# Earlier expert selections for the first token tile, and three-pass table sums for every second late key

**Profile.** One profiled execution on the slowest core, in us unless ns is written; L12 is line 12 of the kernel. 1 busy time (PEld: TensorE's weight loads), 2 busy tenths in 40 slices (PEclk: granted clock), 3 DMA queues, 4 the chain that ended last, 5 costly groups with the idle time before them and its releaser, 6 DMA issues.

```text
span 1716.4 us, 18701 instructions
## 1 busy us (share of the span) xinstructions
PE 1638.7 (95%) x6876; PEld 1154.5 (67%) x6876; DVE 1134.7 (66%) x2464; ACT 221.7 (13%) x486; POOL 606.7 (35%) x536
## 2 busy tenths in 40 slices
PE   8999999989999889999999888999999999999997
PEld 7788877986655575788887666666666666444443
DVE  4442157130277789999976998888676686755655
ACT  2201024101121102211111221110010010000000
POOL 2000000000047663544562322575554545544330
PEclk9999999999999999999999999999999999999999
DMA  8514200673379997998997778999999999999993
GB/s 308 193 56 150 95 19 1 236 253 129 115 276 395 412 358 257 340 383 331 387 388 268 215 215 284 407 409 409 410 410 410 410 406 410 410 409 409 401 399 124
DMA packets 153670, 510.53 MB, mean 297 GB/s; under 512 B 14519, under 2 KB 41144, under 8 KB 144964
## 3 DMA queue, kind: packets, MB, share of 16 engines
q0 software_dynamic: 74672, 271.55, 41.0%
q1 hardware_dynamic: 78908, 237.79, 37.3%
HBM read 497.71 MB, written 16.29 MB: 299 GB/s over the span
## 4 chain that ended last, share of the span: by engine, by line
PE 85%; DMA 7%; DVE 6%; issue 1%; ACT 1%; SPq 0%; ACTq 0%
PE ps L728 84%; DMA arena<-in_u_cols_dram 4%; DVE arena L1574 1%; DMA arena<-in_w_mem_kv_dram 1%; PE ps L740 1%; DVE arena L1578 1%; DVE arena L1655 1%; DMA arena<-in_w_in_dram 1%; DVE hotg L1578 1%; DVE arena L1589 1%; DMA arena<-in_v_tab_dram 1%; DVE arena L1266 0%; DVE arena L1263 0%; ACT arena L1029 0%; DVE hT_low L1315 0%
## 5 line engine op out<-in xcount | busy, mean ns | idle before, releaser
L728 PE MATMUL ps<-arena 128*128 128x256 f32 (+6 forms) x5752 | 1453.1, 414 | 43.8 <-issue 10.6
L728 PEld LDWEIGHTS ps<-arena 128*128 128x128 f32 (+2 forms) x5752 | 995.4, 188 | 489.9 <-issue 284.1
L690 POOL DMA_INDIRECT arena<-in_u_tab_dram,experts x256 | 306.2, 1196 | 700.6 <-DVE dots L1589 359.6
L1615 DVE SCALAR_TENSOR_TENSOR arena<-arena,coef 128x1024 f32<-128x1024 f32 x240 | 309.2, 1288 | 115.1 <-DMA arena<-in_v_tab_dram,experts 114.3
L1589 DVE CUSTOM_DVE_ANT_0 arena<-arena 128x1024 f32<-128x1024 f32 x256 | 312.8, 1224 | 103.8 <-DMA arena<-in_u_tab_dram,experts 103.4
L702 POOL DMA_INDIRECT arena<-in_v_tab_dram,experts x256 | 290.1, 1133 | 190.1 <-DVE arena L1615 131.1
L1029 ACT ACTIVATE arena<-ps 128x256 f32<-128x256 f32 (+2 forms) x204 | 85.0, 420 | 670.7 <-PE ps L728 637.0
L1029 ACT ACTIVATE arena<-ps,bT 128x128 f32<-128x128 f32 (+2 forms) x68 | 36.4, 537 | 303.1 <-PE ps L728 303.0
L728 PE MATMUL ps<-hT_low,w_high 128*128 128x512 f32 x160 | 62.7, 392 | 1.1 <-DVE hT_low L1315 1.1
L1433 DVE TENSOR_TENSOR arena<-arena,ps 128x128 f32<-128x128 f32 (+1 forms) x32 | 13.3, 416 | 76.2 <-PE ps L728 64.8
L728 PE MATMUL ps<-hT_high,w_low 128*128 128x512 f32 x160 | 62.3, 389 | 0.0
(11 more groups left out here) (136 smaller groups left out, 699.3 us busy)
## 6 DMA issues: line engine op xcount, KB each, us to landing
arena<-in_u_cols_dram SPq DMA_DIRECT2D x128, 512.0 KB, 6.8
arena<-in_v_tab_dram SPq DMA_DIRECT2D x128, 512.0 KB, 6.8
arena<-in_w_in_dram SPq DMA_DIRECT2D x37, 1024.0 KB, 5.5
arena<-in_w_o_dram SPq DMA_DIRECT2D x8, 1024.0 KB, 7.8
arena<-in_w_pq_dram SPq DMA_DIRECT2D x8, 1024.0 KB, 5.5
gates_kept<-arena SPq DMA_DIRECT2D x16, 512.0 KB, 3.8
arena<-gates_kept SPq DMA_DIRECT2D x8, 1024.0 KB, 10.2
beta_copies<-beta_rows SPq DMA_DIRECT2D x1, 4608.0 KB
```

The lines of the kernel that those rows point to most:

```text
L690: nc.gpsimd.indirect_dma_start(out=u_ring[:, n % ROWS, :], out_offset=None, in_=u_tab[0], in_offset=bass.IndirectOffsetOnAxis(ap=experts[: ...
L728: return nc.tensor.matmul(dst, lhsT, rhs, start=start, stop=stop, skip_group_check=True)
L1615: nc.vector.scalar_tensor_tensor(out=y_acc, in0=row, scalar=by, in1=y_acc, op0=ALU.mult, op1=ALU.add).then_inc(v_used, 1)
```

**Timings so far.**

- median of the timed runs: 1724.05 us
- the profiled execution, its time and its span: 1718.19 us, 1716.4 us
- PE busy: 1638.7 us (95%)
- DVE busy: 1134.7 us (66%)
- ACT busy: 221.7 us (13%)
- POOL busy: 606.7 us (35%)
- DMA: 510.53 MB, mean 297 GB/s
- chain that ended last: PE 85%, DMA 7%, DVE 6%

**Task.**

```python
h = layer_norm(ALPHA * h + merged @ w_o, ln_g, ln_b)         # first norm
q = (xt @ w_pq).reshape(n_tok, 8, 2, 64)
s1, s2 = scores of the two halves of q against 128 sub-keys each
v1, i1 = lax.top_k(s1, 16); v2, i2 = lax.top_k(s2, 16)
sc, ic = lax.top_k(v1[..., :, None] + v2[..., None, :], 16)  # selection
experts = e1 * 128 + e2
gate = softmax(sc)
act = gelu(einsum('tkd,td->tk', u_tab[experts], xt))
y = einsum('tk,tkd->td', gate * act, v_tab[experts])
out = layer_norm(ALPHA * h + y, ln2_g, ln2_b)
```

**Modification.** Every second key from 71 to 123 (27 keys, `FAST`) is summed from rounded parts. ScalarE copies the value rows and the gated activations to a rounded 32-bit format (`high_parts`), VectorE subtracts these from the originals (`low_parts`), and TensorE adds three products, high with low, high with high, low with high, in place of one f32 product.

Tile 0's first four selection steps are made directly behind its norm, ahead of the units of tiles 1 to 3, where two steps stood between the units. Only two units (before: eight) stand ahead of tile 0's queries in TensorE's order. Pairs in the tail go from 50 to 62, beside the dots from 44 to 42, in the first 64 keys of sums from 100 to 92, in the last 64 from 59 to 57.

```diff
-YO_PAIRS, TAIL_PAIRS = 40, 50
-TOP_PAIRS = 44
+YO_PAIRS, TAIL_PAIRS = 52, 62
+TOP_PAIRS = 42
-V_PAIRS = (100, PAIRS_IN - TAIL_PAIRS - NORM_PAIRS - TOP_PAIRS - REST_PAIRS - sum(X_PAIRS) - 100)
+V_PAIRS = (92, PAIRS_IN - TAIL_PAIRS - NORM_PAIRS - TOP_PAIRS - REST_PAIRS - sum(X_PAIRS) - 92)
+FAST = range(71, KEYS - LAST, 2)
+HIGH_AHEAD, LOW_AHEAD = 3, 2
+LATE_LAG = 6
-FIRST_TOPS = 6
-TOP_PAIR = {6: 2, 51: 4, 74: 6, 122: 8, 134: 10, 166: 12, 198: 14}
+FIRST_STEPS = 4
+TOP_PAIR = {40: 4, 80: 6, 108: 8, 134: 10, 166: 12, 198: 14}
-DOTS_UNTIL = 13
+DOTS_UNTIL = 7
-EARLY_NEXT = 8
+EARLY_NEXT = 2
...
 def tail_pairs(n):
     if n < YO_UNITS:
         if n < DOTS_UNTIL:
-            return max(0, LAG * (n - FIRST_TOPS) // (DOTS_UNTIL - FIRST_TOPS))
-        return min(YO_PAIRS, LAG + (YO_PAIRS - LAG) * (n - DOTS_UNTIL) // (YO_UNITS - 2 - DOTS_UNTIL))
+            return LAG * (n + 1) // DOTS_UNTIL
+        return min(YO_PAIRS, LAG + (YO_PAIRS - LAG) * (n + 1 - DOTS_UNTIL) // (YO_UNITS - 2 - DOTS_UNTIL))
...
+        v_high = parts_at("v_high", 178, 8, 2)
+        v_low = parts_at("v_low", 144, 24, 2 * TAB_RING)
+        a_high = parts_at("a_high", 100, 4, 4)
+        a_low = parts_at("a_low", 170, 4, 4)
...
 (TensorE, table_sums)
+                if e in FAST:
+                    pe.wait_ge(v_low_ready, 2 * (FAST.index(e) + 1))
+                    (v_h, v_l), (a_h, a_l) = v_parts(e), a_parts(e)
+                    for r in range(GT):
+                        toks = slice(r * P, (r + 1) * P)
+                        for half in range(2):
+                            cols = slice(half * 512, (half + 1) * 512)
+                            for a, v in ((a_h, v_l), (a_h, v_h), (a_l, v_h)):
+                                last = mm(y_ps[:, r, cols], a[:, toks], v[:, cols], False, False)
+                    last.then_inc(vt_used, 1)
+                    return
...
 (ScalarE)
+            def high_parts(e):
+                f, (j, turn, _) = FAST.index(e), v_turn(e)
+                sca.wait_ge(vt_landed[j], 16 * (turn + 1))
+                if f >= 2:
+                    sca.wait_ge(vt_used, FAST[f - 2] + 1)
+                nc.scalar.activation(v_parts(e)[0], v_place(e), ACT.Copy).then_inc(v_high_ready, 1)
+                sca.wait_ge(regated, (e - CW) // GRP + 1)
+                nc.scalar.activation(a_parts(e)[0], acts[:, act_slot(e), :], ACT.Copy).then_inc(v_high_ready, 1)
...
-                    after_pairs(v_pairs(c, max(0, i - ACT_LAG)), v_pairs(c, max(0, i + 1 - ACT_LAG)))
-                after_pairs(v_pairs(c, CW - ACT_LAG), v_pairs(c, CW))
+                    lag = LATE_LAG if c else ACT_LAG
+                    if c * CW + i + HIGH_AHEAD in FAST and c:
+                        high_parts(c * CW + i + HIGH_AHEAD)
+                    after_pairs(v_pairs(c, max(0, i - lag)), v_pairs(c, max(0, i + 1 - lag)))
+                after_pairs(v_pairs(c, CW - lag), v_pairs(c, CW))
...
 (VectorE)
+            def low_parts(e):
+                f = FAST.index(e)
+                (v_h, v_l), (a_h, a_l) = v_parts(e), a_parts(e)
+                dve.wait_ge(v_high_ready, 2 * (f + 1))
+                nc.vector.tensor_tensor(v_l, v_place(e), v_h.bitcast(F32), ALU.subtract).then_inc(v_low_ready, 1)
+                mine = acts[:, act_slot(e), :]
+                nc.vector.tensor_tensor(a_l, mine, a_h.bitcast(F32), ALU.subtract).then_inc(v_low_ready, 1)
...
             first_norm(0)
+            for s in range(0, FIRST_STEPS, STEP_PAIR):
+                top_halves(s)
+                top_pairs(s)
             for n, key in enumerate([key for key in dve_tail if key[1] == 1]):
                 tail_unit(key)
-                if n == FIRST_TOPS - 2:
-                    top_halves(0)
-                if n == FIRST_TOPS:
-                    top_pairs(0)
                 pairs(tail_pairs(n - 1) if n else 0, tail_pairs(n))
...
-            pairs(v_pairs(1, 0), v_pairs(1, CW))
+            for i in range(CW):
+                if CW + i + LOW_AHEAD in FAST:
+                    low_parts(CW + i + LOW_AHEAD)
+                pairs(v_pairs(1, i), v_pairs(1, i + 1))
```

More of the change, by code:

```diff
@@ L486, in build @@
         out_ready, out_stored = sem("out_ready"), sem("out_stored")
+        v_high_ready, v_low_ready = sem("v_high_ready"), sem("v_low_ready")
         y_full = sem("y_full")
@@ L531, in v_place, with v_parts, a_parts @@
             return vt_ring[:, j, :] if j < TAB_RING else ut_ring[:, j - TAB_RING].rearrange("p k e -> p (k e)")
+        def v_parts(e):
+            j = v_turn(e)[0]
+            return v_high[:, FAST.index(e) % 2, :], v_low[:, j + TAB_RING if j < TAB_RING else j - TAB_RING, :]
+        def a_parts(e):
+            return a_high[:, FAST.index(e) % 4, :], a_low[:, FAST.index(e) % 4, :]
         def act_slot(e):
@@ L1175, in _ @@
                 elif key[1] == 1:
-                    if n == FIRST_TOPS:
-                        for s in range(2):
+                    if n == 1:
+                        for s in range(FIRST_STEPS):
                             gates_of(s)
-                    if n >= FIRST_TOPS + 2:
+                    if n >= 3:
                         after_pairs(tail_pairs(n - 3), tail_pairs(n - 2))
```

**Outcome.** Faster: a run takes 1.0% less time than it did.

The changed kernel took 1706.69 us, the median of 5 runs (1703.91 to 1711.3), against 1724.05 us before, the median of 5 (1720.79 to 1727.91): a ratio of 0.9896, 95% interval 0.987 to 0.9921. The profiled execution took 1703.91 us, its span was 1702.1 us.

What follows compares the result with a forecast made beforehand. It took the last stage, from about 1050 us, to be bound by TensorE nearly alone, with the DMA engines just as full. Rounded sums save 20.5 us and the tail loses 4: 1724 - 20.5 + 4 = about 1707 us, range 1696 to 1720.

Steps and rivals of the forecast that it cites:

- a loss of 4 us in the tail: Tail before 640 us: twelve more pairs and one more selection cost 4 us, earlier gather starts paying for most.
- a gain of 20.5 us from the rounded sums: Last 64 keys: twelve rounded products replace four f32 products, 2.71 for 3.47 us a key; 27 keys save 20.5 us.
- It just fits: Last 64 keys: 80 MB of transfers, 196 us at 409 GB/s, keep up with TensorE's about 201 us.
- its milder way to the other side: Last 64 keys: fast keys wait for VectorE's low parts, queued behind late gathers; no size or chance of its own.

**Why the time was right and the sum behind it wrong.**

The prediction said 1707 us, and 1706.69 us were measured. It reached this by two terms, a loss of 4 us in the tail and a gain of 20.5 us from the rounded sums. Both were wrong, and that they cancelled was luck.

**The main cause.** The time comes from the new order in the tail and the pairs moved there, not from the rounded sums. With the rounded sums taken out of the change the kernel took 0.9888 of the time before; the whole change took 0.9896. With the rounded sums alone on the old schedule it took 1.0006. With the new order alone, no pair moved and the later selections at their old places, it took 0.9923 (0.99 to 0.9947): about 70% of the gain. The rest, 0.9923 to 0.9888, goes with the ten moved pairs and the new places of three later selections, which no run takes apart; the two intervals overlap, but the traces point the same way: from the start of the sums to the end the stage took 667.3 us with 59 pairs in its second half and 661.0 us with 57 and eight fewer in the first.

**The first step that failed: the tail, put at a loss of 4 us, gained.** The prediction priced it by the DMA, which had no room at 580 us, and took the earlier start of the gathers for no more than a refund. The TensorE time that it saw lost there, 7 us from 580 to 600 us, held the answer: TensorE waited 7.37 us before the output products until VectorE had merged the last branch, behind three pairs with late rows; in another execution of the old order 11.24 us. With the selections right behind the first norm, the pairs start some 47 us earlier (the first dot product at 431 us, 478 us before), none stands ahead of the last merge, and the wait is 1.28 us. The 192 output products behind it took 43.41 us before and 41.68 us in the changed kernel: the granted clock from 580 to 600 us was 0.83 on average before, part of the stretch at the lower of TensorE's two levels (1.2 and 2.4 GHz), after TensorE had stood still, and 1.00 after the change. In the traces the stage of table sums began at 1044.5 us in the changed kernel, against 1050.7 and 1062.5 us in the two traces of the old order. The wait and the quicker products make 7.8 us; the order alone was worth 13.7 us in the medians (1730.56 to 1716.82 us).

**The rounded sums, put at 20.5 us, gained nothing that can be told from zero.** Their arithmetic price was right: the trace shows f32 products of two records at 0.434 us each and rounded ones 0.23 us apart, 3.47 us a key against about 2.7. The Trainium skill, in FP8 and Floating Point Precision, section TensorE Precision Notes, says that a true FP32 product takes four passes through the array; the trace roughly agrees, 0.868 us against 0.23 for one rounded product of the same shape, 3.8 times as long. TensorE's last sums did end earlier, at 1684.9 us in the changed kernel and 1694.3 us without the rounded parts, but the span shrank by 4 us only, because VectorE came to the last norms at 1683.8 us and no longer ahead of TensorE.

**The second step that failed** is "It just fits", the overlap of transfers and sums in the last 64 keys. The prediction compared 196 us of transfers with 201 us of products and took the larger. It leaned on ten pairs moved ahead of the scatter stage, but by the change's own numbers only two of them leave this half (59 to 57); eight leave the first half, at whose end the DMA's share then fell to 0.63 (1460 to 1480 us). Before, gathers and sums ran side by side, and VectorE was 9.5 us ahead of TensorE at the end. The rounded parts tie them: a fast key needs two subtractions on VectorE, and in VectorE's program pairs that wait for their rows stand ahead of them; the pairs in turn stand behind subtractions that wait for ScalarE. With 59, 57 and 49 pairs in that half, TensorE's products and weight loads, which overlap in part, waited 33.7, 20.4 and 1.5 us in sum for the low parts, the products alone 11.6, 6.4 and 0 us. With 49 pairs the rounded sums did pay: 650.2 us from the start of the sums against 663.9 us without them, ratios of 0.983 and 0.9917. The prediction named this wait as its milder way to the other side, and gave it no price.

**TensorE's work is not free there either.** With one of the three products left out (24 us of work) the last stage got 7.5 us shorter, and the ratio fell from 0.9896 to 0.9819, about 13 us. I had expected under 5 us from a stage set by gathers alone. The rest turned into waits: the summed wait for the low parts rose from 20.4 to 43.9 us, and from 1540 to 1560 us TensorE was busy for 15.47 of 20 us with the DMA's share at 1.03.

**What stays open.** What the rounded sums are worth in the changed kernel: the two traces differ by 4.1 us in their favour, the ratios 0.9896 and 0.9888 by less than that the other way, and the two intervals together leave some 8 us either way (an estimate). How much of their failure is the tie through VectorE and how much the full DMA engines: TensorE's waits in that half fall into stretches in which the DMA's share is 1.03 (busy 17.53 of 20 us from 1540, 16.42 from 1580 us in the changed kernel), and no run takes the two apart. Whether the moved pairs alone, on the old order, gain anything was not run. What the medians show beyond the 7.8 us seen in the tail: the timed runs of the old order had mean granted clocks of 0.983 to 0.989, those of the order alone 0.988 to 0.993, so part of it may be clock, but no run shows it. Of the 11.8 us between the two traces of the old order at the start of the sums (1050.7 and 1062.5 us), 3.9 us lie in the wait before the output products; where the rest comes from was not tried.

**What to carry to other kernels.**

Where the trace puts a wait of the busiest engine down to "issue", see what the other engines finished in that very microsecond; here that wait earned what the cheaper products in the change as made did not. Cheaper products on the engine that sets the end pay only as far as what feeds them can run ahead: when the feeding work stands in another engine's program behind waits for gathers, the fast engine takes over those waits, so make room there first (moving eight more pairs out of that half turned a gain near zero into 0.9%). And a time that comes out as forecast proves no term of the sum: each part has to be run alone.

**What was not expected of the hardware.**

Work that is tied to a running number moves to another stage when the numbers shift: with one selection slid into the scatter stage and one ahead of the second norm, an order worth 0.77% came out as a loss of 0.57%. A record's own mean says little of the rate: rounded products of 395 to 468 ns each start 0.23 us apart. And a wait of TensorE cost more than its own length: behind 7.37 us of standing still the same 192 products took 43.41 us, behind 1.28 us they took 41.68 us.
